# Lower parts of the dense weights of a hybrid layer: VectorE alone instead of VectorE and GpSimd

### What is the reference?

```python
mod = c_act @ w_ada[l] + b_ada[l]
sh1, sc1, gt1, sh2, sc2, gt2 = [m[:, None, :] for m in jnp.split(mod, 6, axis=-1)]
h = rms_norm(x, g_norm1[l]) * (1.0 + sc1) + sh1
z = h @ w_in[l] + b_in[l]                       # 1024 x 5376
uv = jax.nn.gelu(z[..., OFF_U:OFF_Q], approximate=False)
ya = gmlp_spatial(uv[..., :GM_WIDTH], uv[..., GM_WIDTH:], ln_v_g[l], ln_v_b[l],
                  w_spatial[l], b_spatial[l])
...
yb = swa_sink_attention(partial_rope(q, cos, sin), partial_rope(k, cos, sin), vv, sinks[l])
merged = gate_a * (ya @ w_o_a[l]) + gate_b * (yb @ w_o_b[l])
x = x + gt1 * (merged @ w_out[l])
h2 = rms_norm(x, g_norm2[l]) * (1.0 + sc2) + sh2
y2 = moe_ffn(h2.reshape(b * s, d), w_router[l], b_router[l], w_gate_up[l],
             b_gate_up[l], w_down[l], b_down[l]).reshape(b, s, d)
x = x + gt2 * y2
return rms_norm(x, g_final)
```

### Which lines change?

VectorE makes the whole lower part of every item in one operation over all eight chunks; GpSimd's operations, their event and TensorE's wait for it are gone.

```diff
-        shared = [i for i in range(len(dense)) if i < names.index("ob1")]
-
         def lower(eng, i, chunks):
 
             cols = dense[i][1].shape[1]
@@
             pool.memset(ws[0:CH, :, CH:P], 0.0).then_inc(ev("ws_masked"), 1)
 
-            for i in shared:
-                pool.wait_ge(ev("w_upper_ready"), i + 1)
-                lower(pool, i, slice(KC // 2, KC)).then_inc(ev("w_lower_pool"), 1)
-
             pool.wait_ge(ev("h2_ready"), TILES)
@@
             def w_parts_lower(i):
                 dve.wait_ge(ev("w_upper_ready"), i + 1)
-                lower(dve, i, slice(0, KC // 2 if i in shared else KC)).then_inc(ev("w_lower_dve"), 1)
+                lower(dve, i, slice(0, KC)).then_inc(ev("w_lower_dve"), 1)
@@
                     if n == 2:
                         pe.wait_ge(ev("w_lower_dve"), i + 1)
-                        if i in shared:
-                            pe.wait_ge(ev("w_lower_pool"), shared.index(i) + 1)
```

More of the change, by code:

```diff
@@ L56 @@
           "slot_gate_ready", "slots_ready", "ssq_ready", "std_ready", "table_ready", "trig_ready", "u_gelu",
-          "u_ready", "v_gelu", "var_ready", "vec_steps", "vn_ready", "vp_ready", "w_lower_dve", "w_lower_pool",
+          "u_ready", "v_gelu", "var_ready", "vec_steps", "vn_ready", "vp_ready", "w_lower_dve",
           "w_upper_ready", "ws_masked", "x2_ready", "xe_ready", "xg_done", "xn_ready", "xt_done", "xT_ready",
```

### What did one profiled run look like?

The page is one execution under the profiler, slowest core; times in us unless marked ns, Lnnn a source line. Parts: engine busy times, 40 slices in busy tenths (PEclk is TensorE's granted clock), DMA queues, the critical chain, the costliest instruction groups (busy, mean ns, idle before and its releaser), DMA issues.

```text
span 1352.9 us, 25998 instructions
## 1 busy us (share of the span) xinstructions
PE 1079.2 (80%) x10218; PEld 498.8 (37%) x10219; DVE 417.3 (31%) x988; ACT 225.1 (17%) x433; POOL 97.9 (7%) x43
## 2 busy tenths in 40 slices
PE   3689999987986688666999799997666797866964
PEld 1457677873431122112443344343111133311422
DVE  1487687974221111111222222222111122211214
ACT  2112123033111001000121112121000011100102
POOL 0154344100000000000000000000000000000001
PEclk9699999995997878878999999999887798978977
DMA  9786964687999999999789989649999987999990
GB/s 308 253 321 234 350 233 170 203 343 280 417 417 418 417 417 417 417 415 416 289 362 415 416 342 417 286 189 417 416 418 416 416 338 307 417 415 416 416 403 35
DMA packets 113388, 473.22 MB, mean 350 GB/s; under 512 B 12832, under 2 KB 16672, under 8 KB 80416
## 3 DMA queue, kind: packets, MB, share of 16 engines
q1 hardware_dynamic: 110880, 469.03, 86.9%
q10 hardware_dynamic: 2432, 3.02, 0.8%
HBM read 470.98 MB, written 1.05 MB: 349 GB/s over the span
## 4 chain that ended last, share of the span: by engine, by line
PE 35%; SPq 30%; DMA 25%; issue 4%; DVE 3%; ACT 2%; POOL 0%; ACTq 0%; DVEq 0%
SPq L359 14%; SPq L353 13%; PE bank L1600 12%; PE bank L1257 11%; DMA gate_up<-in_w_down_dram 10%; PE bank L1636 5%; DMA down<-in_w_down_dram 5%; DMA gate_up<-in_w_gate_up_dram 5%; DMA down<-in_w_gate_up_dram 2%; DMA gate_up<-in_w_ada_dram 2%; PE bank L1567 1%; PE bank L1553 1%; DMA gate_up<-in_w_in_dram 1%; PE bank L1279 1%; SPq L348 1%
## 5 line engine op out<-in xcount | busy, mean ns | idle before, releaser
L1600 PE MATMUL bank<-gate_up,mod 128*32 128x512 f32 x2592 | 359.7, 679 | 121.2 <-DMA gate_up<-in_w_gate_up_dram 75.2
L1187 DVE TENSOR_SCALAR front<-bank 128x256 f32<-128x256 f32 x50 | 21.2, 425 | 708.7 <-PE bank L1600 708.7
L1600 PEld LDWEIGHTS bank<-gate_up,mod 128*32 128x32 f32 x2592 | 78.5, 117 | 334.8 <-DMA gate_up<-in_w_gate_up_dram 168.6
L1636 PE MATMUL bank<-gate_up,mod 128*32 128x256 f32 x2496 | 152.1, 387 | 39.4 <-DMA gate_up<-in_w_down_dram 35.7
L1257 PE MATMUL bank<-gate_up_r 128*128 128x512 f32 (+1 forms) x544 | 137.0, 397 | 16.7 <-DVE gate_up_r L749 11.1
L1257 PEld LDWEIGHTS bank<-gate_up_r 128*128 128x128 f32 x544 | 100.3, 192 | 45.4 <-issue 22.3
L1636 PEld LDWEIGHTS bank<-gate_up,mod 128*32 128x32 f32 x2496 | 74.6, 110 | 105.8 <-DMA gate_up<-in_w_down_dram 52.1
L1600 PE MATMUL bank<-down,mod 128*32 128x512 f32 x608 | 87.9, 693 | 31.4 <-DMA down<-in_w_gate_up_dram 29.3
L720 ACT ACTIVATE front<-front 128x256 f32<-128x256 f32 x50 | 20.8, 417 | 537.6 <-DVE front L1187 537.6
L328 POOL TENSOR_TENSOR gate_up_r<-gate_up,gate_up_r 128x2048 fp32r<-128x2048 f32 (+1 forms) x14 | 88.7, 6339 | 117.6 <-DVE gate_up_r L749 117.6
L527 POOL TENSOR_TENSOR gate_up<-x_sb,gate_up 128x1024 f32<-128x1024 f32 x2 | 4.7, 2348 | 1031.6 <-DVE x_sb L1210 1031.6
(11 more groups left out here) (256 smaller groups left out, 815.8 us busy)
## 6 DMA issues: line engine op xcount, KB each, us to landing
gate_up<-in_w_gate_up_dram SPq DMA_DIRECT2D x204, 1024.0 KB, 20.8
gate_up<-in_w_down_dram SPq DMA_DIRECT2D x104, 1024.0 KB, 23.0
down<-in_w_gate_up_dram SPq DMA_DIRECT2D x52, 1024.0 KB, 20.8
gate_up<-in_w_ada_dram SPq DMA_DIRECT2D x12, 2048.0 KB, 9.5
down<-in_w_down_dram SPq DMA_DIRECT2D x24, 1024.0 KB, 24.6
gate_up<-in_w_in_dram SPq DMA_DIRECT2D x10, 2048.0 KB, 14.5
gate_up<-in_w_o_a_dram SPq DMA_DIRECT2D x2, 2048.0 KB, 7.8
gate_up<-in_w_o_b_dram SPq DMA_DIRECT2D x2, 2048.0 KB, 10.3
```

Of the source, the lines that this page charges most:

```text
L1187: dve.tensor_scalar(g_cap, banks[4][:, 0:HW], LIMIT, None, ALU.min).then_inc(ev("g_ready"), 1)
L1600: last = pe.matmul(banks[4][q * BM:(q + 1) * BM, :], xT[:, k % KG, k // KG, :], w[:, :, q * HW:(q + 1) * HW], start=(k == 0), stop=(k == K ...
L1636: last = pe.matmul(banks[7][q * BM:(q + 1) * BM, 0:HW], hidT[:, k % KG, k // KG, :], w[:, k % 2, q * HW:(q + 1) * HW], start=(k == 0), sto ...
```

### How long did it take before?

| | |
|---|---|
| median of 3 runs | 1353.52 us (1350.73 to 1355.14) |
| the profiled execution's own time | 1354.68 us |
| its span | 1352.9 us |
| TensorE (PE) busy | 1079.2 us, 80% |
| TensorE weight load (PEld) | 498.8 us, 37% |
| VectorE (DVE) | 417.3 us, 31% |
| ScalarE (ACT) | 225.1 us, 17% |
| GpSimd (POOL) | 97.9 us, 7%; line 328 makes 88.7 us of it, 14 operations |
| DMA | 473.22 MB, mean 350 GB/s |

### What was predicted before the run?

TensorE is nearly always busy in the dense projections, so only its waits can be won: 1.5 us plus 0.3 to 2.3 us, nearly all reaching the end as 1.8 to 3.8 us; predicted 1351.2 us, range 1347.5 to 1354.8.

### Faster or slower?

Run time stayed within half a per cent, down by 0.2%.

| | before | with the change |
|---|---|---|
| median of 20 runs | 1352.48 us (1349.39 to 1355.14) | 1349.17 us (1346.79 to 1352.69) |
| span of the profiled execution | 1352.9 us | 1345.0 us |

The medians differ by 3.3 us. The ratio of the two kernels is 0.998, with a 95% interval of 0.9972 to 0.9988; in microseconds of the kernel before that is 2.7 us faster (1.6 to 3.8), clear of the noise and inside 0.3%. The two profiled executions differ by 7.9 us, more than the medians; what the change itself did has to be read stage by stage.

A forecast was written before the change was run, and what follows sets the result against it.

The forecast's parts named there:

- The wait for GpSimd at the second weight: Dense projections: of TensorE's 2.8 us wait, 2.3 us won as the lower part completes at 75.5 instead of 77.8 us.
- the step that failed: At 71 us, TensorE's clock may fall; two passes would end near 77.5 us, shrinking 2.3 us to about 0.3; somewhat likelier.
- The reason given for the fall: Before 71 us: the first weight's shorter wait lengthens TensorE's idle time from 3.56 to 5.5 us or more.
- The wait of 2 us for the first weight's lower part: At 53 us: shrinks by about 2 us, but no gain, since the next weights land only near 69 us.
- The attention probabilities: Ahead of the softmax: VectorE gets 4.4 us back against 2.2 us added, so TensorE's 1.5 us wait should go.
- Nearly all of it reaches the end: Expert stage: its loads start with the dense stage's progress, so nearly all the gain, 1.8 to 3.8 us, reaches the end.
- The fear of a slower kernel: From 71 us: half clock for 8 us and a delayed softmax, some 4 us, 1358 us; slower by over 0.3%: 0.08.

### Why was the prediction right, and which of its terms were mis-sized?

**The outcome.** The change made the kernel 2.7 us faster (ratio 0.998, 0.9972 to 0.9988; 1349.17 us against 1352.48). The forecast was 1351.2 us and within 0.3%, from a gain of 1.8 to 3.8 us. (The 1351.2 us were counted from 1353.5 us, the median of three runs; that of 20 is 1352.5 us.) The main cause: VectorE's lower parts and casts can't run at the same time as GpSimd's half of a lower part, so the split had saved nothing. With GpSimd's share cut from four chunks to two, and VectorE's raised to six, GpSimd's operation fell only from 6.66 to 5.57 us, as its work begins when VectorE's 3.36 us are over. Split, a lower part took 6.7 us; VectorE alone makes it in 4.43. And in GpSimd's time VectorE's next operations stood still: some 30 us of VectorE's busy time before were such waits, for when 28.8 us of work had been added its busy time was 1.4 us less. TensorE won from this twice: 1.5 us where it had waited for GpSimd's half of the second weight's lower part, and 1.6 us at the attention probabilities, which come by way of VectorE. The Trainium skill, in "SBUF — State Buffer", section "Who interferes with whom", says that VectorE and GpSimd share a pair of ports that is taken for a whole instruction, and that a VectorE operation with two SBUF inputs, or a cast in a two-port mode, excludes a GpSimd operation that reads SBUF. This case agrees: a subtraction, a cast and an operation on 16 elements per partition were all held (5.46, 5.63 and 3.09 us for 1.23, 1.22 and 0.17 us).

**The wait for GpSimd at the second weight: right mechanism, about the right size, partly for a wrong reason.** Per weight VectorE makes a cast (the upper part) and then the lower part, and TensorE makes two passes of eight matmuls that need the cast alone and a third that needs the lower part. The second weight's lower part was forecast complete 6.8 us after the start of the cast, and was (70.03 + 4.43 - 67.70 = 6.76). The gain at the matmul behind the third pass was 1.5 us: between 0.3 us, if TensorE's clock fell, which was held likelier, and 2.3 us if not. The clock did fall (granted 0.50 from 71.5 to 73.7 us, 1.00 after that), and the step that failed is the price of that. Both passes were expected slow, to end at 77.5 us, some 8.8 us after the cast; the first took 3.61 us and the second 2.09, nearly full speed, and the third pass began 7.8 us after the start of the cast, against 9.2 before. With TensorE kept busy by other matmuls ahead, the granted clock was 1.00, the first pass took 2.11 us and the third began at 6.8 us: the fall costs 1.0 us there, not 2.

**The reason given for the fall was wrong.** The forecast put it down to the change: the first weight's lower part ready sooner, hence a longer idle time. But in two kernels whose program is that of before up to the second weight (one with the lower parts of two later weights made whole, one with the second weight's) TensorE was idle for 4.62 and 4.57 us, and its first pass took 3.75 and 3.55 us. With the change the idle time was 4.90 us, little more. The profile of before, with 3.56 us idle and a pass of 2.08 us, was the exception: TensorE came to this wait at 67.6 us, against 65.6 and 65.9 us in the two others, and the cast began at 68.7 us, later by less (67.8 and 68.1 us). In the kernel before the fall costs next to nothing, since the third pass waits for GpSimd anyway (9.21 us after the cast with the slow pass, 9.18 without).

**The wait of 2 us for the first weight's lower part: no gain, as forecast, but it didn't go.** It was to shrink by about 2 us and shrank by 1.1, from 2.0 to 0.9 us: counted from the start of the cast, the lower part was ready 2.1 us sooner (8.5 instead of 10.6 us), but the two passes ahead of the wait also ended sooner (52.2 instead of 53.6 us). It is no gain: TensorE then waited 1.73 us for an adaLN weight and 4.90 us for the second weight, whose cast could only start when its load had landed (67.70 us).

**The attention probabilities: right.** VectorE's added work (2.1 us per weight) is less than the waits removed (4.4 us at one cast, 2.9 at an operation on 16 elements), and TensorE's wait of 1.5 us went. With the lower parts of the two weights ahead of the softmax made whole and nothing else, the probabilities came 1.52 us sooner, counted from the second weight's cast, and the kernel took 1350.66 us, 0.9989 of before (0.9979 to 1.0).

**Nearly all of it reaches the end: about right.** With 10.9 us more in the dense stage the kernel took 8.5 us more (6.1 to 10.9), about 0.8 for each. The change won 3.4 us up to the first matmul of the experts, 1.5 + 1.6 + 0.3 us; 0.8 of that is 2.7 us, the measured difference. The 0.3 us behind the softmax had no term in the forecast: they are smaller gaps around 249 us, where a third pass of before started at 249.29 us, just after GpSimd's half was ready (249.15 us). That the result lies in the middle of 1.8 to 3.8 us is in part luck: this unforeseen term, and a fall of the clock at half the price forecast, make up for the fifth that doesn't reach the end. And the account isn't closed to the microsecond: with the second weight's lower part alone made whole the kernel took 0.9975 of before (0.9963 to 0.9986), at least 1.9 us less, where its profile shows 1.3 us up to the experts. What makes up the rest stays open.

**The fear of a slower kernel** (TensorE at half clock for 8 us, the softmax delayed by VectorE's added work) did not come true: the slow pass lasted 3.6 us, and VectorE came to the softmax sooner.

### What carries over to other kernels?

Before work is split between VectorE and GpSimd, compare GpSimd's operation in places where VectorE's operations began ahead of it by different times. If what is left, counted from the end of VectorE's operation, is the same everywhere (4.4 us here, out of 6.66 us behind a half of 2.29 us and out of 4.93 us behind the rest of a short cast), the two take turns. The split then costs GpSimd's slower pace: 4.4 us for half of a lower part that VectorE makes whole in 4.43 us. Look for VectorE's operations that are far too long for their size (3.09 us for 16 elements per partition): they are waits shown as busy time, and giving up the split may leave VectorE with less busy time than it had. And count a gain on TensorE from a fixed event (here a cast released by its load), not from spans: a single pair of spans differed by 7.9 us where the change was worth 2.7.

### What did the runs show of the hardware beyond what was expected?

- Which operation began first decides who waits: GpSimd's half lasted 6.66 us when VectorE's half, 2.29 us, had begun 0.04 us ahead. With 0.5 us of a cast of VectorE left, GpSimd's lasted 4.93 us, and VectorE's next operation, a subtraction of 1.23 us that began 0.03 us after the cast, lasted 5.46 us behind it: GpSimd, which had waited, went first.
- Not all of VectorE's operations are held. While GpSimd's half ran from 71.11 to 77.77 us, two bias additions that take one input from TensorE's result (bank) took 1.28 us together, as without GpSimd; the cast behind them took 5.10 us instead of 2.28.
- After 4.57 to 4.90 us of idle TensorE's next eight matmuls took 3.55 to 3.75 us in four kernels, at a granted clock of 0.50 for most of it (1.00 up to 70.1 us and 0.50 from 70.5 us with the change, where the pass began at 70.14); after 3.56 and 0.48 us of idle they took 2.08 and 2.11 us, at 1.00. How long the slow stretch lasted differed: the eight after them took 2.09 and 2.15 us in two profiles, 2.62 and 2.67 in two others. The idle time just ahead does not settle it, though. At the first weight, where a slow pass had gone ahead in both, 16 matmuls took 5.51 us after 2.01 us of idle in the profile of before (granted 0.61 from 55.6 to 60.0 us), and 3.92 us after 2.95 us of idle in that of the kernel with the second weight's lower part alone made whole. What decides between the two is not shown.
- The longer lower part on VectorE (4.43 us) delays ScalarE as well: a bias addition behind it releases an activation, and TensorE's matmul behind the third pass waited 0.33 us for the copy behind that, once its own clock was full.
